# Three splits moved behind rows, one root moved forward, and the last norm divided between ScalarE and VectorE

## The chip, the cores and the metric

The kernel runs on one core of one Trainium2 chip. The metric is the time of one execution in device microseconds, the median of several runs. TensorE is called PE here, ScalarE ACT and VectorE DVE in the rows; SyncE (SP) issues every transfer of weights and of the result.

## What is computed

The reference is a backbone of two layers over 256 latent tokens of width 2048 (with 256 context tokens that only the first layer reads), in fp32:

```python
D_MODEL, SEQ, DEPTH, N_HEADS, Q_LORA, KV_LORA, D_FF = 2048, 256, 2, 16, 512, 512, 5632

def _rmsnorm(x, g):
    y = x * lax.rsqrt(jnp.mean(x * x, axis=-1, keepdims=True) + NORM_EPS)
    return y * g

def _conv_ffn(h, w_up, conv_w, conv_b, w_down):
    u = _dwconv3(h @ w_up, conv_w, conv_b)       # width 3 along the tokens
    val, gate = jnp.split(u, 2, axis=-1)
    return (val * jax.nn.silu(gate)) @ w_down

def reference(x, c, ctx, c_ctx, ...):
    for i in range(DEPTH):
        sh1, sc1, g1, sh2, sc2, g2 = _ada(c, ada_w[i], ada_b[i])       # silu(c) @ w + b, in six
        hx = _rmsnorm(x, norm1_g[i]) * (1 + sc1) + sh1
        ...
        yx = _mla(hx, hc, ...) if i % 2 == 0 else _fourier_mix(hx, fno_w)
        x = x + g1 * yx
        x = x + g2 * _conv_ffn(_rmsnorm(x, norm2_g[i]) * (1 + sc2) + sh2, ...)
    return _rmsnorm(x, final_norm_g)
```

`_mla` projects both streams to latents of 512 (queries) and 512 (keys and values) and a rotary key of 64, normalises the latents, and expands them head by head.

## The kernel before

Activations lie transposed: 128 features on the partitions, 256 tokens along the free axis. A "row" is one such block of 128 features, so x and h have 16 rows. Every fp32 product is made of three matmuls in a rounded fp32 type: each operand is split in a high part (a cast on ScalarE) and a low part (the rest, a subtraction on VectorE), and `product` (L1417, L1418, L1419) adds high by high, high by low and low by high in one bank of PSUM.

**The weights** are 642 chunks of 128 x 1024 (512 KB, 8 units of 128 columns), which pass through a ring of four slots: SyncE loads `raw`, ScalarE casts it to `w_hi` (`split`, L506, the cast L512), VectorE subtracts to `w_lo` (`split`, L867, L870), and PE waits for `lo_done`. A slot is loaded again when it is split, cast again when PE has used the chunk (`chunk_used`). Each engine has its own program, written out by hand in order, and the engines meet by counting semaphores; where an engine's program has a split between two other steps is therefore the order of its work, and a step behind a split waits for whatever the split waits for. VectorE also accumulates the adaLN maps on the side (`ada_step`, L897, 128 x 2048 a step), which PE sums up later.

**The latents** (first layer). PE makes four banks of key-value latents; ScalarE squares them, PE sums the squares, VectorE makes the variance (L932), ScalarE the root (`std(2, NTOK)`, L590, 512 columns for both streams), VectorE the inverse (L918) and then the normalised latents (L988), all in `kv_normalise` (L981). Around these stand splits: the chunk `C_HEAD` is the first of the weights that expand the latents. ScalarE squares the four query latents (`cq_square`, L578) ahead of it. The keys' rotary part is copied to `kro` (L964) and rotated by a matmul of PE (`turn_keys`, L1582).

**An FFN** starts with `normed` (L742 ScalarE, L1189 VectorE): row by row VectorE makes `h_pre` (x by scale by root, L1197), ScalarE casts to `h_hi`, VectorE makes `h_lo` (L1202), two rows behind. PE meanwhile runs `wide` (L1792): it takes h row by row, four output tiles at once (12 matmuls a row), from eight chunks of two rows each, so it needs row k of h_lo and chunk k/2. The tuples `WIDE_HI` and `WIDE_LO` (L267) say behind which step m of the row loop an engine does the splits of chunks 2 to 7; row m - 2 of h_lo is made in step m, ahead of the split.

The FFN's 44 pairs of tiles (value and gate, 128 features each) come in two parts of 32 and 12. For a pair (`pair`, L757 ScalarE, L1210 VectorE) ScalarE applies the middle tap, VectorE the outer taps (L1220, L1223), ScalarE SiLU (L768), VectorE the product `ga` (L1227), ScalarE its high part `a_hi` (L770), VectorE its low part `a_lo` (L874); between these steps each engine does the four splits of the chunks that PE needs next. The pairs of the second part run in a loop (`Fori`, L804 ScalarE, L1313 VectorE) of six iterations with two pairs each, in which chunk numbers, addresses and semaphore values are computed in registers. Behind each part the down projection follows (`ffn` of PE, L1830); in the second part PE's tile t takes rows 0 to 11 of a, 36 matmuls, in one of two banks, and so waits (`y_free`) until VectorE has added tile t - 2 to x (`residual`, L1166, the operation L1171). VectorE's program there has three splits and two residuals for two tiles, and in layer 0 an adaLN step before tiles 0, 2, 8 and 10 (`PART_ADA`, L1321). Behind a residual ScalarE squares the row for the next norm (`residual_square`, L722), GpSimd adds the squares, and PE sums them over the partitions.

**The end.** After the last residual ScalarE squares row 15, PE sums (`residual_sum`, L1432), ScalarE takes the root (`row_std`, L525, L528), VectorE inverts it (L918) and makes the 16 rows of the result, each x by the final gain by the inverse root (L1407). SyncE stores four rows at a time (L471, L472).

## Time and profile before

| what | value |
|---|---|
| median of 3 runs (least to most) | 2102.63 us (2102.53 to 2104.52) |
| profiled execution | 2102.22 us, of which the trace spans 2100.4 |
| PE busy | 2044.4 us, 97% of the span, 17136 matmuls |
| VectorE busy | 1610.9 us, 77% |
| ScalarE busy | 1046.2 us, 50% |
| HBM read and written | 544.16 MB and 2.10 MB, 260 GB/s over the span |
| w_hi casts on ScalarE (L512) | 642, 1051 ns each |
| w_lo subtractions on VectorE (L870) | 642, 1239 ns each |

A row of the trace gives start and length of an instruction and, in square brackets, how long its engine stood idle before it and which instruction of which line released it. PE's matmuls are pipelined: they are recorded as longer than the distance from one to the next. The clock of PE that the chip granted is given as a share of 2.4 GHz.

### The profile page before, as it was taken

How to read it: one execution, taken by the hardware profiler on the slowest of the kernel's cores; microseconds unless marked ns; L12 is line 12 of the kernel's file. 1: busy time of each engine (PE TensorE's matmuls, PEld its weight loads, DVE VectorE, ACT ScalarE, POOL GpSimd, SP SyncE). 2: the span in 40 equal slices, each digit the busy share in tenths (PEclk: the TensorE clock that was granted, in tenths of full speed). 3: DMA queues.
4: the chain of work that ended last, by engine and by line, in shares of the span. 5: the costliest groups of instructions: out<-in, count | busy, mean ns of one | idle time of the engine just before them, and what ended most of it. 6: DMA issues, size and time to landing. Idle time of an engine off the chain costs nothing.

```text
span 2100.4 us, 44911 instructions
## 1 busy us (share of the span) xinstructions
PE 2044.4 (97%) x17136; PEld 1972.5 (94%) x17136; DVE 1610.9 (77%) x1892; ACT 1046.2 (50%) x1489; POOL 79.4 (4%) x63
## 2 busy tenths in 40 slices
PE   6999999999999999999999999999999999999997
PEld 4688888998999999999999989999999999999997
DVE  4348889898888888988888868898886665546665
ACT  4446656545555555333455443465555553335552
POOL 0000000130000000000000301100000000000012
PEclk8999999999999999999999999999999999999999
DMA  9974566796888888899888818868876555555563
GB/s 382 400 281 151 201 238 232 278 382 211 299 299 294 303 301 292 349 388 377 305 295 294 295 57 296 324 220 299 291 239 192 191 188 194 195 190 191 191 195 125
DMA packets 127805, 547.37 MB, mean 261 GB/s; under 512 B 14576, under 2 KB 15088, under 8 KB 107120
## 3 DMA queue, kind: packets, MB, share of 16 engines
q1 hardware_dynamic: 127728, 546.31, 73.2%
q8 instruction: 52, 0.85, 0.2%
q14 instruction: 25, 0.20, 0.0%
HBM read 544.16 MB, written 2.10 MB: 260 GB/s over the span
## 4 chain that ended last, share of the span: by engine, by line
PE 86%; DVE 8%; DMA 2%; ACT 2%; issue 1%; SPq 0%; DVEq 0%; ACTq 0%
PE bank L1417 27%; PE bank L1419 26%; PE bank L1418 26%; DVE acc L897 3%; DMA early<-early_w 2%; DVE w_lo L870 1%; PE bank L1515 1%; PE bank L1423 1%; PE bank L1425 1%; PE bank L1424 1%; PE bank L1502 1%; DVE negmax L1073 1%; DVE pt_lo L874 1%; DVE rstd L918 0%; ACT prob L644 0%
## 5 line engine op out<-in xcount | busy, mean ns | idle before, releaser
L870 DVE TENSOR_TENSOR w_lo<-raw,w_hi 128x1024 fp32r<-128x1024 f32 x642 | 788.0, 1239 | 198.8 <-ACT w_hi L512 195.5
L512 ACT CAST w_hi<-raw 128x1024 fp32r<-128x1024 f32 x642 | 673.0, 1051 | 524.1 <-PE bank L1419 398.2
L1417 PE MATMUL bank<-h_hi,w_hi 128*128 128x256 f32 x3216 | 892.3, 277 | 2.8 <-DVE h_lo L1202 2.7
L1418 PE MATMUL bank<-h_lo,w_hi 128*128 128x256 f32 x3216 | 890.8, 277 | 0.0
L1419 PE MATMUL bank<-h_hi,w_lo 128*128 128x256 f32 x3216 | 890.8, 277 | 0.0
L1417 PEld LDWEIGHTS bank<-h_hi,w_hi 128*128 128x128 f32 x3216 | 605.4, 188 | 5.9 <-issue 3.4
L1418 PEld LDWEIGHTS bank<-h_lo,w_hi 128*128 128x128 f32 x3216 | 604.6, 188 | 0.2 <-issue 0.2
L1419 PEld LDWEIGHTS bank<-h_hi,w_lo 128*128 128x128 f32 x3216 | 604.4, 188 | 0.0
L1417 PE MATMUL bank<-a_hi,w_hi 128*128 128x256 f32 x1408 | 390.1, 277 | 2.0 <-DVE a_lo L874 2.0
L1419 PE MATMUL bank<-a_hi,w_lo 128*128 128x256 f32 x1408 | 389.5, 277 | 0.0
L1418 PE MATMUL bank<-a_lo,w_hi 128*128 128x256 f32 x1408 | 389.4, 277 | 0.0
L897 DVE SCALAR_TENSOR_TENSOR acc<-ada,silu_c,acc 128x2048 f32<-128x2048 f32 x156 | 366.4, 2357 | 10.0 <-issue 6.5
L1417 PEld LDWEIGHTS bank<-a_hi,w_hi 128*128 128x128 f32 x1408 | 264.6, 188 | 4.0 <-DVE a_lo L874 2.4
L1419 PEld LDWEIGHTS bank<-a_hi,w_lo 128*128 128x128 f32 x1408 | 264.4, 188 | 0.0
L1418 PEld LDWEIGHTS bank<-a_lo,w_hi 128*128 128x128 f32 x1408 | 264.4, 188 | 0.0
L764 ACT ACTIVATE cv<-bank,conv_s 128x256 f32<-128x256 f32 x168 | 94.5, 563 | 155.6 <-PE bank L1419 155.6
L1220 DVE SCALAR_TENSOR_TENSOR cv<-bank,conv_s,cv 128x255 f32<-128x255 f32 x168 | 80.6, 480 | 49.9 <-ACT cv L764 49.2
L1223 DVE SCALAR_TENSOR_TENSOR cv<-bank,conv_s,cv 128x255 f32<-128x255 f32 x168 | 81.1, 483 | 24.2 <-DVE cv L1220 15.1
L874 DVE TENSOR_TENSOR a_lo<-ga,a_hi 128x256 f32 (+1 forms) x88 | 37.5, 426 | 59.2 <-ACT a_hi L770 57.3
L770 ACT CAST a_hi<-ga 128x256 f32 x84 | 34.2, 407 | 95.8 <-DVE ga L1227 95.8
L488 POOL TENSOR_TENSOR sq<-sq,sqt 128x256 f32<-128x256 f32 x52 | 71.5, 1374 | 177.2 <-ACT sqt L729 177.2
L1417 PE MATMUL bank<-f_hi,w_hi 128*128 128x256 f32 x256 | 72.2, 282 | 1.2 <-DVE f_lo L874 1.2
(198 smaller groups left out, 1995.0 us busy)
## 6 DMA issues: line engine op xcount, KB each, us to landing
raw<-weights SPq DMA_DIRECT2D x642, 512.0 KB, 4.9
ada<-ada_late SPq DMA_DIRECT2D x159, 1024.0 KB, 5.2
early<-early_w SPq DMA_DIRECT2D x64, 512.0 KB, 8.6
ctx_s<-ctxT SPq DMA_DIRECT2D x4, 512.0 KB, 5.3
x<-xT SPq DMA_DIRECT2D x4, 512.0 KB, 8.5
outT<-h_pre SPq DMA_DIRECT2D x4, 512.0 KB, 2.6
dft_s<-dft SPq DMA_DIRECT2D x1, 1040.0 KB, 8.2
ada_first<-ada_late SPq DMA_DIRECT2D x1, 1024.0 KB, 11.6
```

The source lines that it names most:

```text
L488: pool.tensor_tensor(sq[:, 0:SEQ], sq[:, 0:SEQ], sqt[:, m % 2, :], ALU.add).then_inc(sq_done, 1)
L512: act.copy(w_hi[:, slot, :], raw[:, slot, :]).then_inc(hi_done, 1)
L764: act.activation(cv[:, s, g, :], bank[(T0 + 2 * s + g) % 4][:, 0:SEQ], ACT.Identity, bias=taps[:, :, 3], scale=taps[:, :, 1]).then_inc(mid ...
L770: act.copy(row(a_hi, j), ga[:, :]).then_inc(a_hi_done, 1)
L870: dve.tensor_tensor(w_lo[:, slot, :], raw[:, slot, :], w_hi[:, slot, :].bitcast(f32), ALU.subtract)\
L874: dve.tensor_tensor(dst, src, hi_part.bitcast(f32), ALU.subtract).then_inc(done, 1)
L897: dve.scalar_tensor_tensor(acc[:, :], chunk, col, acc[:, :], ALU.mult, ALU.add)\
L1220: dve.scalar_tensor_tensor(v[:, 1:SEQ], b[:, 0:SEQ - 1], t[:, :, 0], v[:, 1:SEQ], ALU.mult, ALU.add).then_inc(left_done, 1)
L1223: dve.scalar_tensor_tensor(v[:, 0:SEQ - 1], b[:, 1:SEQ], t[:, :, 2], v[:, 0:SEQ - 1], ALU.mult, ALU.add).then_inc(tile_taken, 1)
L1417: pe.matmul(out, wh, hi_part, start=first, stop=False)
L1418: pe.matmul(out, wh, lo_part, start=False, stop=False)
L1419: return pe.matmul(out, wl, hi_part, start=False, stop=last)
```

## The change

The change moves splits, one root and a part of the last norm; which products are computed stays as it was. No weight chunk is loaded, cast or split more or less often.

- In the wide start of both FFNs VectorE splits chunk 2 behind row 2 of h_lo instead of row 0, and chunk 3 behind row 4 instead of row 3. ScalarE's casts stay where they were.
- In the latents ScalarE takes the root behind two of the four squares of query latents, ahead of the cast of `C_HEAD`, and VectorE inverts it ahead of the split of that chunk.
- In the last pair of each FFN's second part the cast and the split of the fourth chunk come behind a_hi and a_lo, instead of ahead of SiLU and of the product. To that end the last iteration of the loop is written out behind it on both engines.
- In layer 1 ScalarE multiplies each row of x by the final gain, behind its square, into `h_pre`; VectorE then multiplies four rows at once by the inverse root (three operations of four rows, two of two rows), instead of sixteen operations of one row with both factors. SyncE stores in five pieces with the same bounds, instead of four.

The pieces of the diff stand in the order of the file: the numbers, SyncE's end, ScalarE's latents, its FFN and residuals, then VectorE's latents, its FFN and its end.

```diff
@@ -264,8 +264,9 @@
-        WIDE_HI, WIDE_LO = (1, 3, 6, 9, 11, 13), (2, 5, 8, 11, 13, 16)
+        WIDE_HI, WIDE_LO = (1, 3, 6, 9, 11, 13), (4, 6, 8, 11, 13, 16)
+        OUT_ROWS = ((0, 4), (4, 8), (8, 12), (12, 14), (14, 16))
@@ -467,10 +468,10 @@
-            for q in range(4):
-                sp.wait_ge(pre_done, H_OUT + 4 * (q + 1))
-                sp.dma_start(outT[:, 4 * q:4 * q + 4, :], h_pre[:, 4 * q:4 * q + 4, :]).then_inc(stored, 16)
-            sp.wait_ge(stored, 64)
+            for q, (m0, m1) in enumerate(OUT_ROWS):
+                sp.wait_ge(out_done, q + 1)
+                sp.dma_start(outT[:, m0:m1, :], h_pre[:, m0:m1, :]).then_inc(stored, 16)
+            sp.wait_ge(stored, 16 * len(OUT_ROWS))
@@ -585,10 +586,12 @@
-            for t in range(LT):
-                cq_square(t)
+            cq_square(0)
+            cq_square(1)
+            std(2, NTOK)
+            cq_square(2)
+            cq_square(3)
             split(C_HEAD, C_HEAD)
-            std(2, NTOK)
             split(C_HEAD + 1, C_HEAD + 1)
@@ -754,7 +757,7 @@
             def ffn(c0, T0, P0, Y0, layer, after):
-                def pair(c, T, Pn, f, j, s):
+                def pair(c, T, Pn, f, j, s, last=False):
...
-                        split(c + 6 + g, c0 + 2 + g)
+                        if not (last and g):
+                            split(c + 6 + g, c0 + 2 + g)
                     act.wait_ge(tile_taken, T + 2)
                     act.activation(cv[:, s, 1, :], cv[:, s, 1, :], ACT.Silu).then_inc(silu_done, 1)
                     act.wait_ge(gated, Pn + 1)
                     act.copy(row(a_hi, j), ga[:, :]).then_inc(a_hi_done, 1)
+                    if last:
+                        split(c + 7, c0 + 3)
...
-                with act.Fori(0, PARTS[1] // 2) as i:
+                def second_part(i):
                     for s in range(2):
...
+                with act.Fori(0, PARTS[1] // 2 - 1) as i:
+                    second_part(i)
+                second_part(PARTS[1] // 2 - 1)
                 load_sqrt()
+
+                def last_residual(m):
+                    residual_square(Y0 + KT, 2 * layer + 1, (norm_summed, after), m)
+                    if layer:
+                        act.mul(h_pre[:, m, :], x[:, m, :], gain_s[:, 4, m:m + 1]).then_inc(gained, 1)
...
-                        residual_square(Y0 + KT, 2 * layer + 1, (norm_summed, after), m)
+                        last_residual(m)
                         m += 1
                 for m in range(m, KT):
-                    residual_square(Y0 + KT, 2 * layer + 1, (norm_summed, after), m)
+                    last_residual(m)
@@ -981,6 +998,7 @@
             def kv_normalise():
                 invert(2, NTOK)
+                split(C_HEAD, C_HEAD % RING)
...
             variance(NTOK, LORA)
-            split(C_HEAD, C_HEAD % RING)
             kv_normalise()
@@ -1222,16 +1239,20 @@
-                        split(c + 6 + g, (c0 + 2 + g) % RING)
+                        if not (last and g):
+                            split(c + 6 + g, (c0 + 2 + g) % RING)
                     dve.wait_ge(silu_done, Pn + 1)
                     dve.tensor_tensor(ga[:, :], cv[:, s, 0, :], cv[:, s, 1, :], ALU.mult).then_inc(gated, 1)
                     dve.wait_ge(a_hi_done, Pn + 1)
                     lo_of(row(a_lo, j), ga[:, :], row(a_hi, j), a_ready)
+                    if last:
+                        split(c + 7, (c0 + 3) % RING)
...
-                with dve.Fori(0, PARTS[1] // 2) as i:
+                with dve.Fori(0, PARTS[1] // 2 - 1) as i:
                     up(i, c2, P0 + PARTS[0], PARTS[0], single(B_PART0) if layer == 0 else none)
+                up(PARTS[1] // 2 - 1, c2, P0 + PARTS[0], PARTS[0], single(B_PART0) if layer == 0 else none, last=True)
@@ -1403,9 +1425,10 @@
             invert(7, SEQ)
-            for m in range(KT):
-                dve.scalar_tensor_tensor(h_pre[:, m, :], x[:, m, :], gain_s[:, 4, m:m + 1], rstd[:, 0:SEQ],
-                                         ALU.mult, ALU.mult).then_inc(pre_done, 1)
+            for m0, m1 in OUT_ROWS:
+                every = rstd[:, 0:SEQ].unsqueeze(1).broadcast_to([P, m1 - m0, SEQ])
+                dve.wait_ge(gained, m1)
+                dve.tensor_tensor(h_pre[:, m0:m1, :], h_pre[:, m0:m1, :], every, ALU.mult).then_inc(out_done, 1)
```

What moves is seen in three places of VectorE's program. **In the latents**, from the variance of the key-value latents (`rstd<-bank`) to their normalised rows (`ckv`), before:

```order
L932 TENSOR_SCALAR rstd<-bank 128x512
L870 TENSOR_TENSOR w_lo<-raw,w_hi 128x1024
L918 RECIPROCAL rstd<-rstd 128x512
L985 TENSOR_SCALAR sq<-bank 128x256
L988 SCALAR_TENSOR_TENSOR ckv<-bank,lgain_s,rstd 128x512 x4
```

and with the change:

```order
L949 TENSOR_SCALAR rstd<-bank 128x512
L935 RECIPROCAL rstd<-rstd 128x512
L887 TENSOR_TENSOR w_lo<-raw,w_hi 128x1024
L1003 TENSOR_SCALAR sq<-bank 128x256
L1006 SCALAR_TENSOR_TENSOR ckv<-bank,lgain_s,rstd 128x512 x4
```

The inverse of the root now stands directly behind the variance, and the split of the chunk `C_HEAD` behind it.

**At the wide start of layer 0's FFN**, from the first three rows of h_pre on (h_lo is the low part of a row, w_lo that of a chunk), before:

```order
L1197 SCALAR_TENSOR_TENSOR h_pre<-x,scl,rstd 128x256 x3
L1202 SCALAR_TENSOR_TENSOR h_lo<-h_pre,mod,h_hi 128x256
L870 TENSOR_TENSOR w_lo<-raw,w_hi 128x1024
L1197 SCALAR_TENSOR_TENSOR h_pre<-x,scl,rstd 128x256
L1202 SCALAR_TENSOR_TENSOR h_lo<-h_pre,mod,h_hi 128x256
L1197 SCALAR_TENSOR_TENSOR h_pre<-x,scl,rstd 128x256
L1202 SCALAR_TENSOR_TENSOR h_lo<-h_pre,mod,h_hi 128x256
L1197 SCALAR_TENSOR_TENSOR h_pre<-x,scl,rstd 128x256
L1202 SCALAR_TENSOR_TENSOR h_lo<-h_pre,mod,h_hi 128x256
L870 TENSOR_TENSOR w_lo<-raw,w_hi 128x1024
L1197 SCALAR_TENSOR_TENSOR h_pre<-x,scl,rstd 128x256
```

and with the change:

```order
L1214 SCALAR_TENSOR_TENSOR h_pre<-x,scl,rstd 128x256 x3
L1219 SCALAR_TENSOR_TENSOR h_lo<-h_pre,mod,h_hi 128x256
L1214 SCALAR_TENSOR_TENSOR h_pre<-x,scl,rstd 128x256
L1219 SCALAR_TENSOR_TENSOR h_lo<-h_pre,mod,h_hi 128x256
L1214 SCALAR_TENSOR_TENSOR h_pre<-x,scl,rstd 128x256
L1219 SCALAR_TENSOR_TENSOR h_lo<-h_pre,mod,h_hi 128x256
L887 TENSOR_TENSOR w_lo<-raw,w_hi 128x1024
L1214 SCALAR_TENSOR_TENSOR h_pre<-x,scl,rstd 128x256
L1219 SCALAR_TENSOR_TENSOR h_lo<-h_pre,mod,h_hi 128x256
L1214 SCALAR_TENSOR_TENSOR h_pre<-x,scl,rstd 128x256
L1219 SCALAR_TENSOR_TENSOR h_lo<-h_pre,mod,h_hi 128x256
L887 TENSOR_TENSOR w_lo<-raw,w_hi 128x1024
```

The splits of chunks 2 and 3 stood behind rows 0 and 3 of h_lo and now stand behind rows 2 and 4.

**At the end of layer 0's last pair** and the start of the down projection's second part (cv are the taps, ga the product, mod and scl the next modulation, acc_57 an adaLN step, x the residual), before:

```order
L1223 SCALAR_TENSOR_TENSOR cv<-bank,conv_s,cv 128x255
L869 REGISTER_ALU
L870 TENSOR_TENSOR w_lo<-raw,w_hi 128x1024
L1226 REGISTER_ALU
L1227 TENSOR_TENSOR ga<-cv 128x256
L874 ISA
L874 TENSOR_TENSOR a_lo<-ga,a_hi 128x256
L1313 REGISTER_ALU
L1313 COMPARE_AND_BRANCH
L906 TENSOR_TENSOR mod<-bank,bias_s 128x4x4 x2
L913 SCALAR_TENSOR_TENSOR scl<-mod,gain_s 128x16
L897 SCALAR_TENSOR_TENSOR acc_57<-ada,silu_c,acc_57 128x2048
```

and with the change:

```order
L1237 SCALAR_TENSOR_TENSOR cv<-bank,conv_s,cv 128x255
L1240 SCALAR_TENSOR_TENSOR cv<-bank,conv_s,cv 128x255
L1245 TENSOR_TENSOR ga<-cv 128x256
L891 TENSOR_TENSOR a_lo<-ga,a_hi 128x256
L887 TENSOR_TENSOR w_lo<-raw,w_hi 128x1024
L923 TENSOR_TENSOR mod<-bank,bias_s 128x4x4 x2
L930 SCALAR_TENSOR_TENSOR scl<-mod,gain_s 128x16
L914 SCALAR_TENSOR_TENSOR acc_57<-ada,silu_c,acc_57 128x2048
L887 TENSOR_TENSOR w_lo<-raw,w_hi 128x1024
L1188 SCALAR_TENSOR_TENSOR x<-bank,mod,x 128x256
```

The split that stood between the last tap and the product is now behind a_lo, and the loop's address computations and its branch are gone from this piece.

## Rows read from the trace of the kernel before

**Rows 1.** The page's chain that ended last, share of the span by engine.

```profile
PE 86%; DVE 8%; DMA 2%; ACT 2%; issue 1%; SPq 0%; DVEq 0%; ACTq 0%
```

**Rows 2.** The page's costliest groups, PE's matmuls on h_hi and on a_hi.

```profile
L1417 PE MATMUL bank<-h_hi,w_hi 128*128 128x256 f32 x3216 | 892.3, 277 | 2.8 <-DVE h_lo L1202 2.7
...
L1417 PE MATMUL bank<-a_hi,w_hi 128*128 128x256 f32 x1408 | 390.1, 277 | 2.0 <-DVE a_lo L874 2.0
```

**Rows 3.** The waits: us in total, times, longest.

```profile
PE bank L1582 <- DVE kro L964: 0.9, 1, 0.9
```

**Rows 4.** Timeline of VectorE at the end: start us, us, instruction, [idle before <- releaser].

```profile
2082.83 0.48 DVE L1171 SCALAR_TENSOR_TENSOR x<-bank,mod,x 128x256 f32<-128x256 f32 x1 [3.60 <-PE bank L1419]
2086.91 0.48 DVE L1171 SCALAR_TENSOR_TENSOR x<-bank,mod,x 128x256 f32<-128x256 f32 x1 [3.60 <-PE bank L1419]
...
2090.99 6.42 DVE L1407 SCALAR_TENSOR_TENSOR h_pre<-x,gain_s,rstd 128x256 f32<-128x256 f32 x16
```

**Rows 5.** The same of VectorE in the latents.

```profile
152.65 1.23 DVE L870 TENSOR_TENSOR w_lo<-raw,w_hi 128x1024 fp32r<-128x1024 f32 x1 [3.76 <-ACT w_hi L512]
153.79 3.35 DVE L918 RECIPROCAL rstd<-rstd 128x512 f32<-128x512 f32 x1
...
167.04 0.68 DVE L964 COPY kro<-bank 128x512 f32<-128x512 f32 x1
```

**Rows 6.** Timeline of ScalarE at the end.

```profile
2088.70 0.47 ACT L528 ACTIVATE rstd<-bank,eps 128x256 f32<-128x256 f32 x1 [0.79 <-PE bank L1439]
```

**Rows 7.** Timeline of VectorE, wide start of layer 0's FFN.

```profile
485.42 1.23 DVE L870 TENSOR_TENSOR w_lo<-raw,w_hi 128x1024 fp32r<-128x1024 f32 x1 [0.72 <-ACT w_hi L512]
...
486.96 0.48 DVE L1202 SCALAR_TENSOR_TENSOR h_lo<-h_pre,mod,h_hi 128x256 fp32r<-128x256 f32 x1
```

**Rows 8.** Timeline of PE at the same place, h_hi row 1.

```profile
487.49 0.38 PE L1417 MATMUL bank<-h_hi,w_hi 128*128 128x256 f32 x1 [1.03 <-DVE h_lo L1202]
```

**Rows 9.** Timeline of ScalarE, layer 0's last pair.

```profile
1151.37 0.42 ACT L768 ACTIVATE cv<-cv 128x256 f32<-128x256 f32 x1 [0.35 <-DVE cv L1223]
1152.94 0.40 ACT L770 CAST a_hi<-ga 128x256 f32 x1 [1.15 <-DVE ga L1227]
```

**Rows 10.** Timeline of VectorE, layer 0's last pair and residual 0.

```profile
1151.25 1.22 DVE L870 TENSOR_TENSOR w_lo<-raw,w_hi 128x1024 fp32r<-128x1024 f32 x1
...
1153.50 0.42 DVE L874 TENSOR_TENSOR a_lo<-ga,a_hi 128x256 f32 x1 [0.70 <-ACT a_hi L770]
...
1157.64 0.48 DVE L1171 SCALAR_TENSOR_TENSOR x<-bank,mod,x 128x256 f32<-128x256 f32 x1
```

**Rows 11.** Timeline of VectorE, straight code of layer 0's first two pairs.

```profile
514.34 0.43 DVE L874 TENSOR_TENSOR a_lo<-ga,a_hi 128x256 fp32r<-128x256 f32 x1 [0.47 <-ACT a_hi L789]
```

**Rows 12.** Timeline of PE, first matmul on the last a row, both layers.

```profile
1153.98 0.39 PE L1417 MATMUL bank<-a_hi,w_hi 128*128 128x256 f32 x1 [0.96 <-DVE a_lo L874]
...
2025.04 0.39 PE L1417 MATMUL bank<-a_hi,w_hi 128*128 128x256 f32 x1 [1.00 <-DVE a_lo L874]
```

**Rows 13.** Windows: us, PE PEld DVE ACT POOL busy (x), PEclk, DMA share, GB/s.

```profile
1155.00:1159.00 4.00, 4.00 (x38) 4.00 (x37) 4.00 (x4) 2.51 (x4) 0.24 (x1) 1.00 1.00 328
```

**Rows 14.** Timeline of VectorE, residual 0 of layer 1's second part.

```profile
2028.03 0.48 DVE L1171 SCALAR_TENSOR_TENSOR x<-bank,mod,x 128x256 f32<-128x256 f32 x1
```

**Rows 15.** Instructions by line and form, ScalarE, 180 to 470 us.

```profile
L651 ACT ACTIVATE prob<-prob,rinv 128x512 f32<-128x512 f32 x32 | 21.4, 718 | 3.7 <-DVE rinv L1078 3.7
```

**Rows 16.** The page's DMA issues: KB each, us to landing.

```profile
outT<-h_pre SPq DMA_DIRECT2D x4, 512.0 KB, 2.6
```

**Rows 17.** Windows, inside the final stores.

```profile
2094.30:2095.90 1.60, 0.00 (x0) 0.00 (x0) 1.60 (x5) 0.00 (x0) 0.00 (x0) 0.50 0.81 330
```

**Rows 18.** Windows, behind PE's wait at 474.5.

```profile
477.60:481.00 3.40, 3.40 (x14) 2.85 (x11) 1.62 (x2) 1.01 (x2) 3.23 (x2) 0.50 0.91 306
```

**Rows 19.** The tile raw from 1140 to 1180 us, its DMAs.

```profile
DMA to landing us min/median/max: 4.2/5.9/8.6
```

**Rows 20.** The page's DMA queues: packets, MB, share of 16 engines.

```profile
q8 instruction: 52, 0.85, 0.2%
```

More of the change, by code:

```diff
@@ L807, in ffn @@
                         pair(c2 + 8 * i + 4 * s, T0 + 2 * PARTS[0] + 4 * i + 2 * s, P0 + PARTS[0] + j,
-                             PARTS[0] + j, j, s)
+                             PARTS[0] + j, j, s, isinstance(j, int) and j == PARTS[1] - 1)
+                with act.Fori(0, PARTS[1] // 2 - 1) as i:
+                    second_part(i)
+                second_part(PARTS[1] // 2 - 1)
                 load_sqrt()
+                def last_residual(m):
+                    residual_square(Y0 + KT, 2 * layer + 1, (norm_summed, after), m)
+                    if layer:
+                        act.mul(h_pre[:, m, :], x[:, m, :], gain_s[:, 4, m:m + 1]).then_inc(gained, 1)
                 c3 = c2 + 4 * PARTS[1]
@@ L1208, in ffn, with pair @@
                 dve.wait_ge(conv_in, 16 * (layer + 1))
-                def pair(c, Pn, f, j, s, middle=None):
+                def pair(c, Pn, f, j, s, middle=None, last=False):
                     split(c + 4, c0 % RING)
@@ L1229, in pair, with up @@
                     lo_of(row(a_lo, j), ga[:, :], row(a_hi, j), a_ready)
-                def up(i, c, Pn, f, ada_ops, extra=None):
+                    if last:
+                        split(c + 7, (c0 + 3) % RING)
+                def up(i, c, Pn, f, ada_ops, extra=None, last=False):
                     for s in range(2):
                         ada_ops(i, s)
-                        pair(c + 8 * i + 4 * s, Pn + 2 * i + s, f + 2 * i + s, 2 * i + s, s, extra if s else None)
+                        pair(c + 8 * i + 4 * s, Pn + 2 * i + s, f + 2 * i + s, 2 * i + s, s, extra if s else None,
+                             last and s == 1)
                 def both(late):
```

2 lines of the change are left out of this document (1 added, 1 removed).

## The prediction

> **What bounds the kernel.** I read the chain that ended last first [rows 1]: PE carries 86% of it, VectorE 8%. So a microsecond counts where PE stands still, or behind PE's last matmul. Next the costliest groups, for PE's idle time in the two FFNs [rows 2]: 2.7 us in front of h_hi matmuls until a row of h_lo came, and 2.0 us in front of a_hi matmuls until a_lo came. Then the waits, for the one in front of the rotation of the latents' keys [rows 3]: 0.9 us. These are the three places ahead of the end that the change touches. A matmul is recorded as 277 ns [rows 2], but one tile of 36 follows the next after 4.08 us, as the residuals that wait for them show [rows 4], so the pitch is 0.113 us. A gap in the record therefore costs its length plus 0.16.
>
> **Latents: -1.0.** Before, VectorE idled 3.76 us (148.89 to 152.65) for ScalarE's cast of one chunk, split it, and only then inverted the root, 3.35 us [rows 5]. Now ScalarE takes the root right behind the variance. A root of half the width takes 0.47 [rows 6], so I give it 0.7: the inverse runs from 149.6 to 153.0, the split, whose cast is unchanged, to 154.1, and what stood at 157.1 can stand there, 3.0 earlier. If the sum of the query squares, the other thing waited for, held it to 155, 2 us would remain. The copy of kro that released PE was at 167.04 [rows 5]; it has to come only 1.0 earlier. It reads a bank that PE finishes ahead of the 24 value matmuls, 2.7 us before the rotation, so this bank allows that. PE's 0.86 + 0.16 goes. Later waits in the heads hang on PE's own matmuls and move along with it.
>
> **Wide start of both FFNs: -2.35.** VectorE had the split of chunk 2 between rows 0 and 1 of h_lo: it waited 0.72 us for the cast, split for 1.23, and row 1 ended at 487.44 [rows 7]; PE stood 1.03 us [rows 8]. Without the split row 1 ends near 485.5, before PE has done row 0 (one row is 12 matmuls, 1.36 us). The two splits now come behind rows 2 and 3 or so; PE needs them at rows 4 and 6, at 490.4 and 493.1 (487.49 less 1.2, plus three rows and five), while VectorE has them near 487.5 and 490.2. So 1.03 + 0.16 = 1.2. In layer 1 the order is the same; of the 2.7 us in [rows 2] about 1.0 is its row 1, worth 1.15, and 0.67 its row 0, which stays.
>
> **Last pair of the second FFN part: -0.45 in all.** The chain is SiLU, product (ga), cast (a_hi), rest (a_lo), PE. In layer 0 SiLU ended at 1151.79 [rows 9], but the product waited behind the split that began at 1151.25, and a_lo ended at 1153.92 [rows 10]. Without the split the product starts 0.43 earlier. The peeled copy also has constants where the loop computed addresses and wait values: between product and a_lo ScalarE's cast costs 0.70 us of VectorE's idle time in the loop [rows 10], 0.47 in straight code [rows 11]. With as much again ahead (three handovers from tap to SiLU, about 0.1 each) and the one after SiLU, a_lo comes 1.0 to 1.1 earlier, and PE's wait of 0.96 [rows 12] and 1.0 is nearly gone.
>
> But the split still has to be done, and **who stands behind it is the step that I trust least.** PE's tile t reuses the bank of tile t-2, so tile 2 waits for residual 0 on VectorE. Layer 0: PE's row 11 at 1153.98 [rows 12], 0.34 for its three matmuls and 4.08 for tile 1 put tile 2 at 1158.40; residual 0 ended at 1158.12 [rows 10], 0.28 ahead. Now a_lo ends at about 1152.86; the moved cast on ScalarE ends at 1153.4, the split at 1154.6. The modulation, the adaLN step and the next split then start 0.7 late, and residual 0 ends at 1158.8. Tile 2 starts at 1158.85: **+0.45 here**, where 1.1 was to be won. The weight load and the Fourier tables, issued behind this split, leave up to 2 us later while the DMA engines are 100% busy [rows 13]; another 0 to 0.5 may come from residuals 3 and 4. Layer 1 has no adaLN step: there the cast of the following chunk stands behind the table load, which moves 1.0 forward by the chain and 1.0 back by the cast. Residual 0 therefore stays at 2028.03 to 2028.51 [rows 14]; tile 2, at 2029.46 before (2025.04 [rows 12] + 0.34 + 4.08), starts at 2028.56: **-0.9**.
>
> **The end: -1.35.** ScalarE's 16 products x*gain lie behind the squares. A product with a per-partition factor takes 718 ns at 512 columns [rows 15], so 0.4 to 0.6 here. Fifteen lie in a stretch where PE takes 4.08 us a tile and ScalarE has two squares and three casts in two tiles; the last must fit between its square and the root at 2088.70 [rows 6]: residual 15 ends at 2087.39 [rows 4], a square of 0.42 (as SiLU, [rows 9]) at 2087.9, the product near 2088.4. They cost nothing; without that cover the last would cost at most 0.3. VectorE's 16 operations took 6.42, 0.40 each, though one alone lasts 0.48 [rows 4], so 0.08 overlaps. A split of 1024 columns lasts 1.22 [rows 10]; three products of that size at 1.14 and two of 512 at 0.64 (between 0.40 and 1.14 by width) make 4.7. VectorE ends at 2095.75 instead of 2097.41. Then the stores: the last was issued when VectorE ended and landed 2.6 later [rows 16]. At 330 GB/s and 81% busy [rows 17] the engines move 407 GB/s, so 512 KB takes 1.29. Now the first store leaves at 2092.25 and lands at 2094.85; the others come faster than they can be moved, so the end is 2094.85 + 2 x 1.29 + 2 x 0.65 = 2098.7, against 2100.0. Bounds: nothing, if a half store takes as long as a whole one; -2.3 if only VectorE counts (last issue 2095.75, landing in 2.6 - 0.65). I take the middle, as the stores in [rows 17] were already 81% of what the engines have.
>
> Here the Trainium skill (DMA: Bandwidth & Descriptors, section Bandwidth) speaks against the change: it asks for transfers of 1 MiB or more and would have these stores bigger, not smaller. By its fixed 2.0 us plus bytes (section Anatomy of one DMA) a half store saves 0.6 us of landing time, an estimate, much as I took; the trace lands 512 KB in 2.6 where the page's figures give 3.2.
>
> **Sum.** -1.0 - 2.35 + 0.45 - 0.9 - 1.35 = -5.15. The profiled execution took 2102.22 (span 2100.4 and 1.8 around it), 0.4 under the median 2102.63 of the three runs; so 2097.1 for such an execution and **2097.5 us** for the median. A measurement of this kernel tells about 0.2% from no change, 4.2 us: faster means under 2098.4.
>
> **Rivals.**
> (1) The last pair wins only the split's 0.43, because SiLU and not addresses sets it: layer 0 then loses 0.95 (everything is later by the split's 1.2), layer 1 wins 0.4. Sum -4.15, 2098.5. For it: no row shows the peeled pair. Against: the handovers of [rows 11].
> (2) The end gives nothing, because five stores end no sooner than four: sum -3.8, 2098.8. For it: [rows 17]; against: a half store has half the bytes. This is what the skill's rule on size would do here.
> (3) The granted clock. After PE's wait at 474.5 a stretch of 3.4 us ran at 0.50 [rows 18], 1.2 instead of 2.4 GHz, with PE busy throughout, so it cost up to 1.7. All work behind the latents shifts against such stretches; one more gives 2099.2, one less 2095.8.
> (4) Slower: instructions. The peeled iterations are new straight code on ScalarE and VectorE, in layer 0 entered while weights take up to 8.6 us to land [rows 19]. Instructions come by DMA too, 52 packets [rows 20]. If the code behind the loop's exit had to be fetched then, PE would wait for it, less the 1.5 us that ScalarE idles there (0.35 and 1.15 [rows 9]). Fetched in both layers it makes the change a loss from 4.1 us on; at 8.6, twice 7.1, the sum is +9.0, 2111.7; for one layer alone it is 2104.6. Against: at the old exit a_lo was followed without any such wait.
>
> **How the numbers follow.** Forecast 0.51 (2096.5 to 2098.6); rival 1 0.16; rival 2 0.10; clock worse 0.08, better 0.08; rival 4 0.07. Faster by over 0.2%: most of the forecast (0.44), half of rival 1 (0.07), a little of rival 2 (0.02), the better clock (0.08): 0.61. Slower: rival 4: 0.07. Within: 0.32. The range reaches from the better clock with a full gain at the end, 2095.2, to rivals 1 and 2 together, 2099.9, and a little of the clock: 2100.3.
>
> **What would show it.** PE's idle time in front of the rotation, of row 1 of both wide starts and of row 11 in both last pairs gone; a new wait of PE on the residual at tile 2 of layer 0's second part, 1.4 us long, and one of 0.2 in layer 1; VectorE's end in five pieces of 4.7 us in all, landing set by the stores. Wrong: no wait at tile 2 of layer 0 (then about 2096), a wait for chunk 2 or 3 in the wide start, or ScalarE's products holding the casts.

## The result, and the profile after

The change took 2092.45 us (median of 7 runs, 2091.07 to 2097.25) against 2101.07 for the kernel before (7 runs, 2097.20 to 2104.52, the three shown ahead of the prediction among them): ratio 0.997, 95% interval 0.9959 to 0.998. A second comparison, with more runs, gave 2093.14 against 2097.99 (32 runs, 2094.36 to 2103.54): ratio 0.9977, 0.9967 to 0.9986. So by the ratios the change is 4.8 to 6.3 us faster, where 5.15 were forecast; the time itself missed the range of 2095.2 to 2100.3. The two medians of the first comparison lie 8.6 apart because the three runs shown ahead of the prediction are the slowest three of the seven: against the other four (median 2097.88) the change is 5.4 faster.

The profiled execution of the change took 2091.07 (span 2089.3), 11.1 less than the profiled one of before: more than the change is worth in either comparison.

First the places that the prediction named. The page's costliest groups of the change, as in [rows 2] (columns: busy us, mean ns, idle us before them and what ended most of it):

```profile
L1440 PE MATMUL bank<-h_hi,w_hi 128*128 128x256 f32 x3216 | 889.7, 277 | 1.1 <-DVE h_lo L1219 1.1
...
L1440 PE MATMUL bank<-a_hi,w_hi 128*128 128x256 f32 x1408 | 389.4, 277 | 1.2 <-DVE x L1188 1.2
```

The 2.7 us ahead of h_hi are 1.1, which are the first rows of the two FFNs; the 2.0 us that PE waited for a_lo are gone, and in their place stand 1.2 us behind a residual (x): the new wait at tile 2 of layer 0. In the timeline of PE it is this row:

```profile
1157.13 0.38 PE L1440 MATMUL bank<-a_hi,w_hi 128*128 128x256 f32 x1 [1.24 <-DVE x L1188]
```

The timeline of VectorE of the change, first in the latents ([rows 5]), then in the wide start ([rows 7]), then in layer 0's last pair ([rows 10]), in layer 1 ([rows 14]), and at the end ([rows 4]):

```profile
151.65 3.35 DVE L935 RECIPROCAL rstd<-rstd 128x512 f32<-128x512 f32 x1 [0.70 <-ACT rstd L524]
155.04 1.22 DVE L887 TENSOR_TENSOR w_lo<-raw,w_hi 128x1024 fp32r<-128x1024 f32 x1
...
166.13 0.69 DVE L981 COPY kro<-bank 128x512 f32<-128x512 f32 x1
...
485.52 0.48 DVE L1219 SCALAR_TENSOR_TENSOR h_lo<-h_pre,mod,h_hi 128x256 fp32r<-128x256 f32 x1
...
486.74 1.22 DVE L887 TENSOR_TENSOR w_lo<-raw,w_hi 128x1024 fp32r<-128x1024 f32 x1
...
489.46 1.22 DVE L887 TENSOR_TENSOR w_lo<-raw,w_hi 128x1024 fp32r<-128x1024 f32 x1
...
1150.71 0.43 DVE L891 TENSOR_TENSOR a_lo<-ga,a_hi 128x256 fp32r<-128x256 f32 x1 [0.47 <-ACT a_hi L774]
1151.65 1.23 DVE L887 TENSOR_TENSOR w_lo<-raw,w_hi 128x1024 fp32r<-128x1024 f32 x1 [0.52 <-ACT w_hi L513]
...
1156.59 0.48 DVE L1188 SCALAR_TENSOR_TENSOR x<-bank,mod,x 128x256 f32<-128x256 f32 x1
...
2015.43 1.23 DVE L887 TENSOR_TENSOR w_lo<-raw,w_hi 128x1024 fp32r<-128x1024 f32 x1 [0.53 <-ACT w_hi L513]
...
2019.04 0.48 DVE L1188 SCALAR_TENSOR_TENSOR x<-bank,mod,x 128x256 f32<-128x256 f32 x1
...
2081.08 4.70 DVE L1431 TENSOR_TENSOR h_pre<-h_pre,rstd 128x1024 f32<-128x1024 f32 x5
```

The wait in front of the inverse is 0.70 instead of 3.76 ahead of the split. Row 1 of h_lo follows row 0 at once, and the two splits come 1.2 and 3.9 us behind it, early enough that PE waits for neither. The cast of a_hi costs 0.47 of VectorE's time instead of 0.70. Residual 0 of layer 0 ends at 1157.07, and PE's tile 2 starts 0.06 later. The DMA issues of the change's last 20 us ([rows 16]: KB each, us to landing):

```profile
outT<-h_pre SPq DMA_DIRECT2D x3, 512.0 KB, 2.8
outT<-h_pre SPq DMA_DIRECT2D x2, 256.0 KB, 3.1
```

VectorE's five operations at the end take 4.70 us, where 4.7 were predicted; the half stores land no sooner than the whole ones, 3.1 us behind their issue, as each of them queues behind the store ahead: the first store lands after 2.64 us, the other four 3.93 us behind it in all.

### The profile page after: what moved, and what is told of

It reads as the page before. It is cut to its first block, busy times and chain, and to the rows that moved or that the text cites. A ratio compares the mean times of both kernels' runs of the same rounds, so it can differ in the third digit from the quotient of the medians.

```text
span 2089.3 us, 44820 instructions
## 1 busy us (share of the span) xinstructions
PE 2036.8 (97%) x17136; PEld 1965.3 (94%) x17136; DVE 1609.4 (77%) x1881; ACT 1052.3 (50%) x1505; POOL 82.4 (4%) x63
## 4 chain that ended last, share of the span: by engine, by line
PE 86%; DVE 8%; ACT 2%; DMA 2%; issue 1%; SPq 0%; DVEq 0%; ACTq 0%
PE bank L1440 27%; PE bank L1442 27%; PE bank L1441 26%; DVE acc L914 3%; DMA early<-early_w 2%; DVE w_lo L887 1%; PE bank L1446 1%; PE bank L1447 1%; PE bank L1448 1%; PE bank L1538 1%; PE bank L1525 1%; DVE negmax L1090 1%; DVE pt_lo L891 1%; ACT prob L647 0%; PE bank L1483 0%
## 5 line engine op out<-in xcount | busy, mean ns | idle before, releaser
L891 DVE TENSOR_TENSOR a_lo<-ga,a_hi 128x256 f32 (+1 forms) x88 | 37.5, 426 | 58.3 <-ACT a_hi L774 56.5
L774 ACT CAST a_hi<-ga 128x256 f32 (+1 forms) x84 | 34.2, 407 | 94.4 <-DVE ga L1245 94.4
```

The source lines that it names most:

```text
L774: act.copy(row(a_hi, j), ga[:, :]).then_inc(a_hi_done, 1)
L891: dve.tensor_tensor(dst, src, hi_part.bitcast(f32), ALU.subtract).then_inc(done, 1)
```

## PE's pace

What the prediction did not have is in PE's matmuls themselves. Setting the start of each of the 17136 matmuls of the change beside the same matmul before, the difference grows in steps at the places above, and between 1263 and 1386 us steadily, by 0.3 us in every 68 matmuls, where the change altered nothing. (Four other stretches differ too; they are named below.) The groups of PE by line from 1300 to 1340 us in the profile of before (two of its three lines, the Fourier stage's linear product):

```profile
L1418 PE MATMUL bank<-f_lo,w_hi 128*128 128x256 f32 x114 | 32.1, 282 | 0.0
L1417 PE MATMUL bank<-f_hi,w_hi 128*128 128x256 f32 x114 | 32.1, 282 | 0.0
```

and of the change:

```profile
L1441 PE MATMUL bank<-f_lo,w_hi 128*128 128x256 f32 x118 | 32.6, 276 | 0.0
L1440 PE MATMUL bank<-f_hi,w_hi 128*128 128x256 f32 x119 | 32.8, 276 | 0.0
```

In the same 40 us PE did 114 of each instead of 119, at a granted clock of 1.00 (2.4 GHz) and without a wait: one followed the other after 117.8 ns instead of 113.3, 4.5 ns more (distances of neighbouring starts from 1290 to 1350 us). Over the whole execution behind 480 us the profile of before has 1461 matmuls at the slower pace, that of the change 343; I count a matmul as slow where the median of the nine distances around it lies between 115 and 119.5 ns. The difference is 1118 x 4.45 ns = 5.0 us, nearly half of the 11.1 between the two profiles.

Four stretches differ for other reasons: up to the latents (the first 159 us) the profile of the change took 2.1 longer, in the heads (175 to 406 us) 1.5 longer, with 6.8 us at a granted clock of 0.50 instead of 3.4, from there to 483 us 2.0 shorter, with none at 0.50 instead of 3.4, and in the Fourier transform (1216 to 1255 us) 2.0 shorter, with 3.4 instead of 6.8. Here they nearly cancel, at -0.5. Without these stretches and without the slower pace the two profiles of the kernel before (the second is the first experiment below) have 1587.8 and 1587.8 us, the two of the change 1582.1 and 1581.9: the change is worth 5.8.

**Theory 1**: this pace differs between executions of one kernel, and the change is worth what its own steps sum up to. **Theory 2**: the change sets the pace. Two places let them be told apart: the Fourier stage, and the wide starts, where before PE also ran 181 matmuls slowly right behind the wait at row 1.

A second measure helps in all that follows: the time from the first matmul on h_hi row 1 of an FFN to one and the same matmul at the end of its down projection, less 4.45 ns for each slow one. It does not see the load of the first weights, the clock or the pace, and repeats within 0.2 us where the executions of one kernel spread over 8.

## The experiments

Each was timed in five rounds against the kernel before, unless it says a single run. Ratios are to the kernel before.

**The kernel before, again** (no edit).

> The kernel before once more, unchanged, as a control. In its first profile 1461 of PE's matmuls followed each other after 118 ns instead of 113 (from the Fourier products at 1260 to 1386 us, and from 486 to 509), in that of the change 343. Theory 1 (the pace of PE differs between executions of one kernel, and the change's own steps are worth the 5.2 us that were summed up): ratio 1.000, interval within 0.2%; the new profile may well have the Fourier stage at 113 ns, and then a span near 2095. Theory 2 (the change itself sets PE's faster pace): ratio 1.000 as well, but the profile shows the slow pace in the same two places again, some 1460 matmuls, span 2099 to 2101.

Ratio 1.0001 (0.9991 to 1.001). The span is 2095.2, 5.2 less than in the first profile of the same code, and 370 matmuls are slow instead of 1461: 4.9 us. The windows from 1300 to 1340 us show it, first of the profile of before, then of this one (columns as in [rows 13]; the number behind PE's busy time is its matmuls):

```profile
1300.00:1340.00 40.00, 40.00 (x342) 40.00 (x341) 39.37 (x29) 16.94 (x21) 6.27 (x7) 1.00 0.98 365
```

```profile
1300.00:1340.00 40.00, 40.00 (x355) 40.00 (x354) 40.00 (x30) 17.52 (x24) 9.21 (x8) 1.00 1.00 388
```

The waits that the prediction read (0.86 at the rotation, 1.0 at row 1 twice, 0.97 and 1.0 at row 11) are all there again. So the profile that the prediction stood on was one of the longer executions of its kernel: theory 1 holds, theory 2 falls here.

**The change, again** (no edit).

> The change once more. Theory 1: ratio 0.9975 (5.2 us) give or take 0.001; the profile may show the slow pace of 118 ns in other places than the first, span 2089 to 2096. Theory 2: ratio 0.9955 to 0.997, the profile again with some 340 matmuls at the slow pace and a span near 2089.

Ratio 0.9977 (0.9967 to 0.9986), times from 2087.53 to 2096.10. Span 2086.6, 377 slow matmuls, PE's wait at tile 2 1.08.

**Without the part on the wide start.**

```diff
-        WIDE_HI, WIDE_LO = (1, 3, 6, 9, 11, 13), (4, 6, 8, 11, 13, 16)
+        WIDE_HI, WIDE_LO = (1, 3, 6, 9, 11, 13), (2, 5, 8, 11, 13, 16)
```

> The change without its first part: in the wide start of both FFNs the splits of chunks 2 and 3 stand behind rows 0 and 3 of h_lo again. Theory 1: PE waits about 1.0 us in front of h_hi row 1 of both FFNs, and the kernel is 2.3 us slower than the change, ratio to the kernel before 0.9985. Theory 2: the wait at row 1 is what drops PE to the pace of 118 ns behind it (181 and 180 matmuls before), so each place costs 1.2 + 0.8 and the kernel is 3.9 slower than the change, with these matmuls at 118 ns in the profile.

Ratio 0.9994 (0.9985 to 1.0003). PE's wait is back, 1.04 and 1.03 us:

```profile
486.97 0.39 PE L1440 MATMUL bank<-h_hi,w_hi 128*128 128x256 f32 x1 [1.04 <-DVE h_lo L1219]
```

Behind it the matmuls run at 113 ns, so the wait does not bring the slow pace with it, as theory 2 had it. The distance over row 1's first matmul is 1.32 and 1.30 us instead of 0.11 in both layers: the part is worth 1.2 twice. The time says 3.6 with an interval of 2 either way; 542 slow matmuls in layer 1's last 64 us (2.4 us) belong to its profile and are no consequence of the edit.

**Without the part at the end** (sixteen operations with both factors, four stores, no product on ScalarE).

```diff
-            for m0, m1 in OUT_ROWS:
...
-                dve.tensor_tensor(h_pre[:, m0:m1, :], h_pre[:, m0:m1, :], every, ALU.mult).then_inc(out_done, 1)
+            for m in range(KT):
+                dve.scalar_tensor_tensor(h_pre[:, m, :], x[:, m, :], gain_s[:, 4, m:m + 1], rstd[:, 0:SEQ],
+                                         ALU.mult, ALU.mult).then_inc(pre_done, 1)
```

> The change without its last part: sixteen operations of VectorE with both factors and four stores at the end, no product on ScalarE. Theory 1: from PE's last matmul to the end 1.2 to 1.4 us more than with the change (11.7 against 10.5 in the two first profiles), ratio to the kernel before 0.998; nothing else differs. Theory 2 says nothing else for this part. A third reading, that ScalarE's products delay something ahead of the end, would show as a gain elsewhere when they are gone.

Ratio 0.9983 (0.9973 to 0.9993). From PE's last matmul to the end 11.8 us (span 2093.2 less 2081.39), as in both profiles of before (11.74, 11.75); in the twelve profiles that have the part it is 10.5 to 10.6. The part is worth 1.2. Layer 1 takes 719.5 by the second measure, as with the change (719.6), so ScalarE's products, which are gone here, held nothing up. The Fourier stage ran at the slow pace (1184 slow matmuls in all), with the change's first three parts in place: once more the pace is not theirs.

**Without the part in the latents.**

```diff
             cq_square(0)
             cq_square(1)
-            std(2, NTOK)
             cq_square(2)
             cq_square(3)
             split(C_HEAD, C_HEAD)
+            std(2, NTOK)
...
                 invert(2, NTOK)
-                split(C_HEAD, C_HEAD % RING)
...
             variance(NTOK, LORA)
+            split(C_HEAD, C_HEAD % RING)
             kv_normalise()
```

> The change without the part in the latents: root and inverse stand behind the cast and the split of the chunk C_HEAD again. Theory 1 (the prediction's steps hold): PE's wait of 0.86 us in front of the rotation is back, and so are 0.9 to 1.0 us; ratio to the kernel before 0.9982 where the whole change had 0.9977. Rival: the heads behind it are set by VectorE and take the time back, so the kernel is no slower than the change and the offset of PE at the end of the heads is the same.

Ratio 0.9979 (0.9968 to 0.9989): too small for the time to tell. In the waits of this kernel the line is back word for word but for the line numbers:

```profile
PE bank L1603 <- DVE kro L979: 0.9, 1, 0.9
```

A hundred matmuls around the rotation (64 ahead of it, 36 behind) take 13.17 us here and 11.95 in all twelve profiles that have the part, 1.2 less. The heads do not take it back: from 64 matmuls ahead of the rotation to 1536 behind it, it is 247.1 us here, against 245.7 to 246.1 in the eight profiles with the part that, like this one, have 3.4 us at a granted clock of 0.50 in this stretch.

**Without the part on the last pair.**

```diff
-                with dve.Fori(0, PARTS[1] // 2 - 1) as i:
+                with dve.Fori(0, PARTS[1] // 2) as i:
                     up(i, c2, P0 + PARTS[0], PARTS[0], single(B_PART0) if layer == 0 else none)
-                up(PARTS[1] // 2 - 1, c2, P0 + PARTS[0], PARTS[0], single(B_PART0) if layer == 0 else none, last=True)
```

and the same on ScalarE.

> The change with the last pair as it was: no iteration written out, the fourth split ahead of SiLU and of the product. Theory 1: PE waits 0.96 us at row 11 in both layers again and no longer 1.1 to 1.2 at tile 2 of layer 0; layer 0 comes out even within 0.3, layer 1 1.1 slower than the change; ratio 0.9982. Rival (the part is a loss in layer 0 of 0.45, as predicted): 0.65 slower than the change in all, ratio 0.9980. Which it is shows in PE's offset between the two profiles, not in the time.

Ratio 0.9984 (0.9971 to 0.9997). The waits at row 11 are back (1.0 and 1.0), none at tile 2. By the second measure:

| kernel | layer 0: us, slow, less the pace | layer 1: us, slow, less the pace |
|---|---|---|
| before | 728.04, 328, 726.6 | 721.63, 179, 720.8 |
| before, again | 727.28, 159, 726.6 | 720.83, 4, 720.8 |
| the change | 727.44, 148, 726.8 | 719.65, 7, 719.6 |
| the change, again | 727.45, 190, 726.6 | 719.66, 8, 719.6 |
| without the last pair's part | 727.13, 153, 726.5 | 721.50, 182, 720.7 |
| written out, split not moved | 727.30, 328, 725.8 | 720.84, 182, 720.0 |
| split moved in layer 1 alone | 726.51, 148, 725.9 | 719.64, 42, 719.5 |
| one adaLN step behind residual 0 | 729.25, 584, 726.7 | 719.65, 7, 719.6 |
| adaLN before tiles 2, 8, 10, 12 | 728.34, 650, 725.4 | 720.46, 188, 719.6 |

So the part is worth 1.2 in layer 1 and, with two profiles of before and six with it (726.6 to 726.9), minus 0.2 in layer 0.

**The iteration written out, the split not moved.**

```diff
-                             PARTS[0] + j, j, s, isinstance(j, int) and j == PARTS[1] - 1)
+                             PARTS[0] + j, j, s)
...
-                up(PARTS[1] // 2 - 1, c2, P0 + PARTS[0], PARTS[0], single(B_PART0) if layer == 0 else none, last=True)
+                up(PARTS[1] // 2 - 1, c2, P0 + PARTS[0], PARTS[0], single(B_PART0) if layer == 0 else none)
```

> The change with the last iteration written out on both engines, but the fourth cast and split ahead of SiLU and of the product as before, so that only the handovers in straight code differ from the loop. Theory 1 (handovers cost 0.1 to 0.2 us more each in the loop): the wait at row 11 falls from 0.96 to 0.3 to 0.6 us, no wait at tile 2 of layer 0, so layer 0 is 0.5 faster than the change and layer 1 0.5 slower. Rival 1 of the prediction (addresses cost nothing, only the split counts): the wait stays at 0.9 or more in both layers.

Ratio 0.9967 (0.9954 to 0.998). PE's row 11 in layer 0, and VectorE's a_lo ahead of it:

```profile
1151.48 0.38 PE L1440 MATMUL bank<-a_hi,w_hi 128*128 128x256 f32 x1 [0.35 <-DVE a_lo L891]
```

```profile
1151.00 0.42 DVE L891 TENSOR_TENSOR a_lo<-ga,a_hi 128x256 fp32r<-128x256 f32 x1 [0.47 <-ACT a_hi L774]
```

The wait falls from 0.96 to 0.35 without any split moved: the loop's handovers cost 0.6 us, and rival 1 falls. No wait follows at tile 2; layer 0 is 0.8 to 0.9 better than the change, layer 1 0.4 worse.

**One adaLN step behind residual 0** (the change, and in layer 0 the first step of the second down projection moved).

```diff
-                        if t in PART_ADA:
+                        if t and t in PART_ADA:
...
+                            if layer == 0 and t == 0 and e == 1:
+                                ada_step(B_PART0, 12, 0, ADA_AT[B_PART0] + 12)
```

> The change with one step more: in layer 0 the first adaLN step of the down projection's second part stands behind residual 0 instead of ahead of it. Theory 1: residual 0 ends 2.3 us earlier, so PE's wait of 1.1 to 1.2 us at tile 2 goes, nothing else there waits, and the kernel is 1.2 to 1.4 faster than the change, ratio 0.9971. Rival: what stood behind residual 0 is late next (the split of the following chunk or residual 1 at tile 3), a wait of about the same length appears there, ratio 0.9977.

Ratio 0.9976 (0.9966 to 0.9986). The wait at tile 2 is gone and stands at tile 4:

```profile
1164.97 0.38 PE L1442 MATMUL bank<-a_hi,w_hi 128*128 128x256 f32 x1 [0.96 <-DVE x L1188]
```

726.7 in the table: nothing won. The rival is right. VectorE has more to do than time in the first four tiles, and a step that moves inside that stretch only moves the wait.

**Three single runs**, each an edit of the change. The first cuts the end otherwise:

```diff
-        OUT_ROWS = ((0, 4), (4, 8), (8, 12), (12, 14), (14, 16))
+        OUT_ROWS = ((0, 2), (2, 6), (6, 10), (10, 14), (14, 16))
```

> The change with its five pieces at the end cut 2, 4, 4, 4 and 2 rows instead of 4, 4, 4, 2, 2, so that the first store leaves some 0.5 us earlier and VectorE works as long. Theory 1 (the DMA engines, which move 2.1 MB at about 410 GB/s, set the end): from PE's last matmul to the end 0.4 to 0.5 us less than the 10.5 of the change. Rival (the last operation of VectorE and its landing set it): 10.5 to 10.6, as with the change.

From PE's last matmul to the end 10.5: the number is the rival's. VectorE again takes 4.70, and the end comes 3.4 us behind its last operation, against 3.5 with the change (2089.3 - 2085.78). Its reason is not shown, though. The landings of the five stores:

```profile
DMA to landing us min/median/max: 2.0/2.8/3.0
```

The first store, 256 KB with nothing ahead of it, lands in 2.0 us. The second cannot be issued before VectorE has made its four rows, 1.86 us behind VectorE's start, and from its landing on the other 1.25 MB follow in 3.24 us, about 400 GB/s: the engines move them without a break, as in the change. So an earlier first store buys nothing, since VectorE leaves the DMA engines idle behind it. The second run spreads the adaLN steps:

```diff
-        PART_ADA = (0, 1, 4, 5)
+        PART_ADA = (1, 4, 5, 6)
```

> The change with the four adaLN steps of layer 0's second down projection before tiles 2, 8, 10 and 12 instead of 0, 2, 8 and 10, so that none stands ahead of residual 0. Theory 1 (VectorE has a surplus of work around tiles 0 to 5, and the moved split adds to it): the wait at tile 2 goes, none of over 0.3 us appears at tiles 3 to 8, and the stretch from h_hi row 1 to the last a_hi matmul of layer 0, at the pace of 113 ns, is 725.3 to 725.6 us, where the change and the kernel before have 726.6. Rival: the wait moves to tile 4 or 6 again, as it did when only one step moved behind residual 0, and the stretch stays at 726.6.

725.4, and no wait of PE on a residual from tile 2 on: theory 1. The profile's groups of PE from 1145 to 1215 us have 0.0 where the change has 1.2:

```profile
L1440 PE MATMUL bank<-a_hi,w_hi 128*128 128x256 f32 x192 | 54.0, 281 | 0.0
```

Its mean of 281 ns is the slow pace: 1799 matmuls ran at it, the most of all profiles, and the execution took 2095.72 for all that it waits less. The third run moves the split in layer 1 alone:

```diff
-                             PARTS[0] + j, j, s, isinstance(j, int) and j == PARTS[1] - 1)
+                             PARTS[0] + j, j, s, layer == 1 and isinstance(j, int) and j == PARTS[1] - 1)
```

and the same on VectorE.

> The change with the moved split in layer 1 alone; in layer 0 only the iteration is written out and the split stays ahead of SiLU and of the product. Theory 1: layer 0 as in the run with the peeled loops alone (a wait of 0.35 us at row 11, none behind it, 725.8 us at the pace of 113 ns from h_hi row 1 to the last a_hi matmul), layer 1 as in the change (no wait at row 11); together 0.8 us better than the change. Rival: what layer 0 wins is lost at the Fourier stage, whose start waits for other work: the offset of PE at its first matmul is then no earlier.

725.9 and 719.5, as theory 1 had it: 0.9 better than the change. Behind layer 0 nothing takes it back that depends on it: the 367 matmuls from there into the linear product take 51.3 less the pace, as with the change (51.2).

**The spread adaLN steps, timed** (the kernel of the second single run).

> The change with the adaLN steps before tiles 2, 8, 10 and 12, as in the single run before, now timed. From the trace of that run it should be 1.2 to 1.3 us faster than the change on average: ratio to the kernel before 0.997, interval about 0.001 either way. If the wait at tile 2 only hid something else, 0.9977 as the change.

Ratio 0.9966 (0.9953 to 0.9978), median 2092.64 against 2100.27. It is faster than the kernel before; that it is 1.3 faster than the change is shown in the trace (725.3 in layer 0), not in the time, where the intervals of the two overlap.

**The wait ahead of the linear product filled** (the kernel of the run beside it, and seven matmuls on constants that nobody reads).

```diff
+            for _ in range(7):
+                pe.matmul(bank[4][:, 0:SEQ], ones, both_consts, start=True, stop=True)
             pe.wait_ge(tile_taken, T_UP1)
             square(C_FNO, Y_FNO, f_hi, f_lo)
```

> The kernel of the run beside it with seven matmuls on constants, whose result is never read, while PE would stand idle for 1.2 us ahead of the first linear product behind the Fourier stage. Theory 1 (PE's pace is settled when it resumes after a wait, by chance, and kept until the next interruption): with no wait left to resume from, that stage and the wide start behind it run at one pace in all executions. If that is 113 ns, the median is some 2 us lower than beside it and the times spread less (least to most under 6 us instead of 8 to 10); if it is 118, 2 us higher. Rival (the pace comes from something else, as the data's arrival): median and spread as beside it, give or take 0.15 for the seven.

Ratio 0.9975 (0.9965 to 0.9986), median 2096.36 against 2092.64 beside it, from 2092.54 to 2099.78 where the other has 2089.16 to 2102.06. In the profile all 768 matmuls of the stage run slowly (from 1300 to 1340 us):

```profile
L1440 PE MATMUL bank<-f_hi,w_hi 128*128 128x256 f32 x114 | 32.0, 281 | 0.0
```

The seven cost more than the 0.15 that was expected. In the trace they are fourteen:

```profile
1255.50 3.18 PE L1951 MATMUL bank<-const_s 128*128 128x256 f32 x14
```

The linear product starts 2.95 us behind the last matmul ahead of them, where it is 1.48 to 1.51 in the other profiles, so 1.4 to 1.5 us of the difference to the kernel beside it are theirs. What is left of 1.9 us by the ratios, or 3.7 by the medians, does not tell the 2 us of theory 1 from the rival's nothing, as the two intervals overlap; and least to most is 7.2 us, not under 6. The profile shows only that PE can run this stage at the slow pace without having stood idle ahead of it. Nor does the stage's pace alone set how long an execution takes: this one is among the fastest of the eleven (2092.78).

## Why the prediction missed the time

**The step that failed is the base of the sum.** It took 2102.22 and the median 2102.63 as what the kernel takes, and one pitch, 0.113 us, for all of PE's matmuls (first part and sum). The runs showed a lower level: the four other runs of the kernel before beside the change have a median of 2097.9, and the comparisons behind it have 2098.0, 2098.4 and 2100.3 (32, 29 and 22 runs). Of all 103 runs of this kernel, from 2094.3 to 2105.9, only 16 took 2102.5 or more, the three shown among them. From 2097.9 the same sum gives 2092.7, against 2092.45 measured, and from 2098.0 2092.8, against 2093.1.

What made the profiled execution long is the pace: it had 1461 matmuls at 118 ns, 4.9 us more of it than the second profile of the same kernel, which is 5.2 us shorter. What made the other two of the three long, no profile tells. The trace held the hint: of PE's matmuls on f_hi, the record is 282 ns long and not 277, and no step of the sum used it.

Rival 3 had the right kind of thing, a state that an execution falls into, but sized it by one stretch at the lower granted clock, 1.7 us. In the fifteen profiles such stretches between 180 and 1235 us come to 2.9 to 17.1 us, and the pace adds up to 5 that the granted clock does not show. The two profiles of the kernel with spread adaLN steps have spans of 2093.8 and 2094.0: one has some 740 more slow matmuls, the other 17.1 instead of 10.2 us at 0.50. The range was also narrower than its own working: a better clock (2095.8) with a full gain at the end, 0.95 more, is 2094.9 and not 2095.2. The measured time lies below both.

The steps, with what they measured:

- **Latents: -1.0 forecast, -1.2 measured.** The root came at 150.99 and took 0.63 (0.7 estimated). VectorE ended the variance at 150.95, so what stood behind could win 3 us, and kro came early enough.
- **Wide start: -2.35 forecast, -2.4 measured.** No wait for chunk 2 or 3 came.
- **Last pair: -0.45 forecast, -1.0 measured.** The chain came out as costed: from ScalarE's middle tap to the end of a_lo 3.42 us instead of 4.41, and 0.6 of that by the handovers alone. Layer 0's loss at tile 2 was there, a wait of 1.24 and 1.08 where 1.4 was named; it is +0.2 instead of +0.45, as tile 2 of before started at 1158.53, not at the 1158.40 that was worked out (the first matmul behind a wait is followed after 0.22 us, not 0.113), and residual 0 ended 0.1 earlier than put. In layer 1 it is -1.2 instead of -0.9: there too residual 0 came 0.1 earlier, and PE waits for it for a tenth of a us only.
- **The end: -1.35 forecast, -1.2 measured.** VectorE's 4.70 was right, and so was the queue of the stores: the last lands 3.93 us behind the first, where 2 x 1.29 + 2 x 0.65 = 3.88 were put. The lower bound of -2.3, where a half store lands in 2.6 - 0.65, was not reached: that holds for one with nothing ahead of it (2.0), while the queued ones took 3.1. Rival 2 is wrong, since the 1.7 that VectorE saves reach the end less 0.5; whether four stores would have done as well behind VectorE's shorter work, no run shows.
- **Rival 4**, instructions to be fetched behind the loop's exit: none was seen; 52 packets of instructions before and after.

Sum of what was measured: -1.2 - 2.4 - 1.0 - 1.2 = -5.8, against -5.15 forecast, and -4.8 and -6.3 by the two comparisons. All steps but the last pair, which won twice what was forecast, came out within 0.2; the level from which they were counted did not hold.

On the stores, the Trainium skill (DMA: Bandwidth & Descriptors, section Bandwidth) wants large transfers. The trace shows neither a gain nor a loss from the two half ones: in the queue they land within 1.33 us, where a whole one takes 1.29 to 1.31. The fixed 2.0 us plus bytes of the Trainium skill (same title, section Anatomy of one DMA), from which the prediction took an estimate, is a fit for transfers that GpSimd issues. Here SyncE issues them, and the traces have 2.0 us for 256 KB with nothing ahead and 2.6 for 512: the estimated difference of 0.6 holds, the 2.6 and 3.2 that these figures give do not.

## What to carry to other kernels

Before a change of a few us is predicted from one profiled execution, see whether that execution is a typical one: compare the distance of like matmuls in several stretches, see how long the granted clock was low, and do not take the median of three runs for the level of a kernel whose times spread by 0.5%. Small gains are told in the trace, from one fixed instruction to another, long before the times tell them. A wait that moves is not won: look at how much the engine behind it has to do over the next tiles, and move work out of that stretch, not within it.

## What the runs showed of the hardware

- **Two paces of PE.** Pairs of weight load and matmul (128 x 128 weights, 256 columns) follow each other after 113.3 ns, give or take 1, or after 117.8, give or take 2, at a granted clock of 1.00 in both. The pace is settled within five matmuls after PE resumes, and then holds over hundreds of them; it changed at waits or at short matmuls in between. In the linear product behind the Fourier stage all of the 768 matmuls ran slowly in six of the fourteen profiles in which PE waited ahead of it, and at most five did in the other eight. What decides it stays open; in the one profile with the wait filled they ran slowly as well, so PE need not have stood idle for it. The Trainium skill (TensorE: Matmul & The Clock Gate, section Back-to-back issue gap) has the spacing set by both the load and the matmul; its formula for a matmul by itself, 256 / 2.4 + 2.5, would give 109 ns, an estimate. Both paces lie above it, as they would if the load adds to it, but no run here shows a matmul by itself.
- **Stretches at a granted clock of 0.50** (1.2 GHz) differ between executions: the 255 matmuls that begin with the last on a_hi of layer 0 and hold the Fourier transform took 37.2 us in the two profiles with none in it, 37.5 to 37.7 in the five with 3.4 us and 38.5 to 39.6 in the eight with 6.8.
- **Straight code instead of a loop** saved 0.6 us over one pair's chain of handovers between two engines, where the loop has register instructions for addresses and wait values ahead of them (0.70 against 0.47 of idle time for one of them).
- **Stores that queue** land later: 3.1 us for 256 KB behind three of 512 KB, against 2.0 for 256 KB with nothing ahead, and 2.6 for 512 KB when VectorE delivered them more slowly.
